# A fused two-block kernel: every second v row of its last three blocks summed on TensorE, and three output tiles finished ahead of the last block

## The chip, the cores and the metric

The kernel runs on one core of a Trainium2 chip. The metric is the device time of one execution in microseconds (us); below 0.2% a measurement of this kernel can't tell a difference from none.

## The reference

The program computes two blocks on 512 tokens of width 1024 (four tiles of 128 tokens). All but its last part is the same before and after. The last part is `peer_ffn`, followed by a norm:

```python
    sub_scores = jnp.einsum('bshpk,hpnk->bshpn', q, subkeys).astype(jnp.float32)
    top_v, top_i = lax.top_k(sub_scores, PEER_TOPK)
...
    gates = jax.nn.softmax(best_v, axis=-1).astype(h.dtype)
...
        ub = jnp.take(u, eb, axis=0)
        hid = jax.nn.gelu(jnp.einsum('tkd,td->tk', ub, xb), approximate=False) * gb
        vb = jnp.take(v, eb, axis=0)
        return jnp.einsum('tk,tkd->td', hid, vb)
...
        x = x + gate2 * peer_ffn(h2, peer_wq[l], peer_subkeys[l], peer_u[l], peer_v[l])
    return rms_norm_2(x, final_norm_w)
```

Each token picks 16 of 16,384 experts for each of 8 heads; u and v have one row of 1024 floats for each expert. So a token has 128 u rows (dot products with its own vector, GELU, gate) and 128 v rows (a weighted sum).

## The kernel before

The four token tiles go two ways. Tiles 2 and 3 are **dense**: u (`in_ut`) and v (`in_v`) are streamed whole by SP in 128 tiles of 512 KB each, through four buffers (`stream`), and TensorE multiplies all experts: the u pass (L1578), a mixing phase in which gates are placed with one-hot matmuls (L1595), and the v pass (L1603), whose sums stay in PSUM banks 0 to 3.

Tiles 0 and 1 are **gathered**: GpSimd (POOL) fetches for each expert slot the 128 rows of a token tile with an indirect DMA (L1078, 512 KB), into a ring of 8 buffers (`rows`, RING = 8). The work is a list `BLOCKS` of 32 blocks of 16 rows, one per kind, tile and head: `u` of a head, then `v` of the head before it. Blocks 25, 27 and 29 are the u blocks of tile 1, heads 5 to 7; blocks 26, 28, 30 and 31 are the v blocks of heads 4 to 7. For a u row VectorE (DVE) multiplies and sums (L2203) into one column of `hid`; after the 16 rows of a block ScalarE (ACT) takes the GELU (L931). For a v block DVE first makes 16 weights (L2207, L2208) and then adds each row times its weight to a sum in PSUM (L2215). Rows with even and odd `k` go to two sums, `row_sums(0)` in banks 4 and 5, `row_sums(1)` in banks 6 and 7, so that a row waits for the row two before it. The semaphore `row_used` counts consumed rows. A gather waits for the count that frees its buffer, eight rows back.

All orders are written out by hand: each engine runs its own list. In the u pass the table `GELU_AT` says after which streamed tile ACT takes the GELU of a head of tile 0; the rest follow after the mixing phase. Some block boundaries hold top-k work (`top_keys`) with rows taken between its steps; it ends with block 15.

The last part of the program is serial. After block 31 DVE merges the two sums of tile 1 (`sum_rows`, L2248, L2249), adds tile 0, the two dense tiles and tile 1 to the residual (L2252, L2253, L2283, L2284), ACT takes the four sums of squares (L966) and one root (L553), DVE scales the four tiles (L2290), and SP stores each (L508).

```python
                v.wait_ge(row_landed[j], 16 * count)
                v.wait_ge(row_used, TOPK * b + k - 1)
                acc = row_sums(k % 2)
```

Of the kernel before, what the change touches and what calls it, by code (L numbers as in the profile page):

```python
# [20 lines left out]
P = 128  # L21
D = 1024
# [44 lines left out]
GELU_AT = {21: 0, 40: 1, 66: 2, 91: 3, 110: 4}  # L67
# [91 lines left out]
def build_program(nc, a, out):  # L159
# [22 lines left out]
    with ExitStack() as ctx:  # L182
# [191 lines left out]
        hid = at("hid", CONST, 9, [P, SLOTS])  # L374

# [94 lines left out]
        def sync_program(sp):  # L470
# [41 lines left out]
        def scalar_program(act):  # L512
# [412 lines left out]
            def row_gelu(t, h):  # L925
# [4 lines left out]
                act.wait_ge(row_used, TOPK * (block_of("u", t, h) + 1))  # L930
                act.activation(hidg[:, TOPK * h:TOPK * h + TOPK], hid[:, TOPK * h:TOPK * h + TOPK], ACT.Gelu).then_inc(s("row_gelu"), 1)  # L931

            for n in range(NKEYS):
# [8 lines left out]
                if n == 112:  # L942
                    act.wait_ge(s("head_done"), top_done(3, PEER_HEADS - 1))
                    act.activation(gates_d[:], gates_d[:], ACT.Exp).then_inc(s("gates_exp"), 1)
            act.wait_ge(s("slots_tr"), 1)
# [16 lines left out]
            for h in range(PEER_HEADS):  # L962
                row_gelu(1, h)
            for i, t in enumerate((0, 2, 3, 1)):
                act.wait_ge(x_ready, NT * 4 + i + 1)
                act.activation(yout[:, t, :], xf[:, t, :], ACT.Square, accum_out=ssq[:, t:t + 1]).then_inc(usq_ready, 1)  # L966
            act.wait_ge(usq_ready, part_count(4, 0, NT - 1))
            root(meps)


        def gpsimd_program(pool):
# [99 lines left out]
            def gather(b, k):  # L1071
# [3 lines left out]
                if count > 1:  # L1075
                    pool.wait_ge(row_used, TOPK * b + k + 1 - RING)
# [11 lines left out]

            load_scores(0)
            load_scores(1)  # L1090
            for b, (kind, t, h) in enumerate(BLOCKS):
                if kind == "u":
                    pool.wait_ge(s("head_done"), top_done(t, h))
                for k in range(TOPK):
                    if k == RING and b == MIX_AFTER + 1:
                        pool.wait_ge(s("slots_ready"), 1)
                        for m in range(ND // 4):
                            first_hot(m)
                        load_scores(8)
                        load_scores(9)  # L1100
                    if k == TOPK // 2 and b - 1 in TOP_AFTER and TOP_AFTER[b - 1] - 2 < 12:
                        q = TOP_AFTER[b - 1] - 4 + 2
                        if q not in (8, 9) and q < 12:
                            load_scores(q)
                    gather(b, k)


        def tensor_program(pe):
# [463 lines left out]
            for n in range(NKEYS):  # L1572
# [7 lines left out]
                if n == NKEYS - 5:  # L1580
# [5 lines left out]
                    ins.then_inc(s("slots_tr"), 1)  # L1586
            pe.wait_ge(s("hg_ready"), NKEYS)
            for b in range(ND // 4):
# [7 lines left out]
                ins.then_inc(s("mix_mm"), 1)  # L1596
            pe.wait_ge(s("mixed"), ND // 4)
            for n in range(NKEYS):
# [6 lines left out]
                ins.then_inc(s("v_mm"), 1)  # L1605


        def vector_program(v):
# [583 lines left out]

            def next_row():

                b, k = divmod(rows_done[0], TOPK)
                rows_done[0] += 1
                kind, t, h = BLOCKS[b]
                c = slice(TOPK * h, TOPK * h + TOPK)
# [6 lines left out]
                if k == 0:  # L2205
                    v.wait_ge(s("row_gelu"), PEER_HEADS * t + h + 1)
                    link(v.reciprocal(grec[:, h:h + 1], gsum[:, h:h + 1]))  # L2207
                    link(v.scalar_tensor_tensor(wrow[:, c], gates_g[:, t, c], grec[:, h:h + 1], hidg[:, c], ALU.mult, ALU.mult))  # L2208
                v.wait_ge(row_landed[j], 16 * count)
                v.wait_ge(row_used, TOPK * b + k - 1)  # L2210
                acc = row_sums(k % 2)
                if h == 0 and k < 2:
# [33 lines left out]
            def sum_rows(t):  # L2246
                v.wait_ge(row_used, TOPK * (block_of("v", t, PEER_HEADS - 1) + 1))
                link(v.tensor_copy(h2_s[:, t, :], row_sums(0)))  # L2248
                link(v.tensor_tensor(h2_s[:, t, :], h2_s[:, t, :], row_sums(1), ALU.add))  # L2249

            def add_rows(t):
                link(v.tensor_tensor(h2_s[:, t, :], h2_s[:, t, :], gate2f[:], ALU.mult))  # L2252
                v.tensor_tensor(xf[:, t, :], xf[:, t, :], h2_s[:, t, :], ALU.add).then_inc(x_ready, 1)  # L2253
# [4 lines left out]
            for b, (kind, t, h) in enumerate(BLOCKS):  # L2258
# [16 lines left out]
                if (kind, h) == ("v", PEER_HEADS - 1):  # L2275
                    sum_rows(t)
            v.wait_ge(x_landed[0], 64)
            add_rows(0)
            v.wait_ge(s("v_mm"), NKEYS)
            for i in range(2):  # L2280
                acc = ps[:, 2 * i:2 * i + 2, :].rearrange("p a b -> p (a b)")
                v.wait_ge(x_ready, NT * 4 + i + 1)
                link(v.tensor_tensor(rows[0][:], acc, gate2f[:], ALU.mult))  # L2283
                v.tensor_tensor(xf[:, 2 + i, :], xf[:, 2 + i, :], rows[0][:], ALU.add).then_inc(x_ready, 1)  # L2284
            add_rows(1)

            v.wait_ge(usq_ready, part_count(4, 0, NT - 1))
# [64 lines left out]
```

## Time and profile before

| | us |
|---|---|
| median of 3 runs | 3224.68 (3223.52 to 3226.34) |
| the profiled execution, its own time | 3220.92 |
| its span (first to last instruction) | 3219.2 |
| TensorE busy | 2777.4 (86%) |
| VectorE busy | 1669.7 (52%) |
| GpSimd busy | 1317.2 (41%) |
| ScalarE busy | 904.6 (28%) |

Busy shares are means over phases that differ. The u pass takes place between about 2006 and 2497 us of the span, the mixing phase until about 2597, the v pass until about 3047; then only gathers and DVE are left, and the end. The granted clock of TensorE is 1.00 at 2.4 GHz and 0.50 at 1.2 GHz.

### The profile page before, as it was taken

To read this page: it belongs to the slowest core of one execution; us is meant where nothing else is said; L and a number is where in the kernel's file an instruction comes from. 1 tells how busy PE (TensorE), PEld (TensorE's weight loads), DVE (VectorE), ACT (ScalarE), POOL (GpSimd) and SP (SyncE) were. 2 spreads that over 40 slices of the span, in tenths; PEclk is the share of its full clock that TensorE was granted. 3 is DMA by queue.
4 is the path that set the end of the run, shared out by engine and by line. 5 is a ranking of instruction groups with operands and counts; after the bars stand their busy time and mean duration, and the time that the engine had idled before them with its cause. 6 is when DMAs were issued, how large, how long until landed. Compare 5 with 4: busy or idle time off the path is not lost.

```text
span 3219.2 us, 32518 instructions
## 1 busy us (share of the span) xinstructions
PE 2777.4 (86%) x12170; PEld 2116.9 (66%) x12170; DVE 1669.7 (52%) x3196; ACT 904.6 (28%) x1682; POOL 1317.2 (41%) x979
## 2 busy tenths in 40 slices
PE   7999997889888889999896789999978799989800
PEld 6756886668777668887775668888867644434300
DVE  1021044742124234341305637999844999756698
ACT  3255234423324333222325232111101930000000
POOL 4411434634435214434342132444344544544574
PEclk9999999989998989999998799999989999999955
DMA  4300322013223216663331032999988069999997
GB/s 152 98 1 1 98 85 79 7 33 98 72 98 118 72 40 185 192 184 120 86 99 40 1 118 82 378 391 386 367 309 334 13 249 378 406 409 409 407 387 277
DMA packets 216990, 584.37 MB, mean 182 GB/s; under 512 B 23921, under 2 KB 48642, under 8 KB 216322
## 3 DMA queue, kind: packets, MB, share of 16 engines
q1 hardware_dynamic: 137312, 301.22, 27.7%
q0 software_dynamic: 74688, 271.61, 21.7%
q10 hardware_dynamic: 4834, 9.46, 0.9%
q8 instruction: 97, 1.59, 0.2%
q14 instruction: 59, 0.48, 0.0%
HBM read 574.88 MB, written 7.35 MB: 181 GB/s over the span
## 4 chain that ended last, share of the span: by engine, by line
PE 67%; DVE 13%; DMA 9%; issue 6%; ACT 2%; POOL 2%; another core or an unknown queue 0%; SPq 0%; DVEq 0%; POOLq 0%; ACTq 0%
PE ps L1578 14%; PE ps L1144 14%; PE ps L1146 13%; PE ps L1145 13%; DMA rows<-in_v,expert 5%; DMA rows<-in_u,expert 4%; PE ps L1235 2%; DVE rows L2203 2%; POOL rows L1078 2%; DVE ps L2215 1%; PE ps L1110 1%; DVE hg L2244 1%; PE ps L1247 1%; DVE hot L2233 1%; PE ps L1222 1%
## 5 line engine op out<-in xcount | busy, mean ns | idle before, releaser
L983 POOL TENSOR_TENSOR wlo<-wraw,whi 128x1024 fp32r<-128x1024 f32 x258 | 621.3, 2415 | 991.0 <-ACT whi L533 990.8
L533 ACT ACTIVATE whi<-wraw 128x1024 fp32r<-128x1024 f32 x258 | 271.3, 1059 | 874.2 <-PE ps L1146 764.2
L1578 PE MATMUL ps<-haff,stream 128*128 128x256 f32 x2048 | 451.6, 384 | 35.0 <-issue 32.8
L1578 PEld LDWEIGHTS ps<-haff,stream 128*128 128x128 f32 x2048 | 394.3, 193 | 91.8 <-issue 34.5
L1603 PE MATMUL ps<-stream,hg 128*128 128x512 f32 x1024 | 441.6, 594 | 9.0 <-DMA stream<-in_v 8.3
L1144 PE MATMUL ps<-hhi,whi 128*128 128x512 f32 x1096 | 431.7, 394 | 18.7 <-DVE hlo L1712 6.4
L1146 PE MATMUL ps<-hhi,wlo 128*128 128x512 f32 x1096 | 429.5, 392 | 0.0
L1145 PE MATMUL ps<-hlo,whi 128*128 128x512 f32 x1096 | 429.0, 391 | 0.0
L1078 POOL DMA_INDIRECT rows<-in_v,expert x256 | 250.5, 979 | 297.4 <-DVE ps L2215 156.5
L1603 PEld LDWEIGHTS ps<-stream,hg 128*128 128x128 f32 x1024 | 195.0, 191 | 254.9 <-issue 244.9
L1078 POOL DMA_INDIRECT rows<-in_u,expert x256 | 255.9, 999 | 238.8 <-DVE hid L2203 111.7
L2215 DVE SCALAR_TENSOR_TENSOR ps<-rows,wrow,ps 128x1024 f32<-128x1024 f32 x252 | 319.5, 1290 | 64.7 <-DMA rows<-in_v,expert 51.1
L2203 DVE CUSTOM_DVE_ANT_0 rows<-rows,h_s 128x1024 f32<-128x1024 f32 x256 | 312.7, 1224 | 66.5 <-DMA rows<-in_u,expert 54.9
L1144 PEld LDWEIGHTS ps<-hhi,whi 128*128 128x128 f32 x1096 | 206.8, 189 | 64.0 <-issue 12.9
L1146 PEld LDWEIGHTS ps<-hhi,wlo 128*128 128x128 f32 x1096 | 206.4, 188 | 44.5
L1145 PEld LDWEIGHTS ps<-hlo,whi 128*128 128x128 f32 x1096 | 206.9, 189 | 43.3
L939 ACT ACTIVATE hg<-ps 128x256 f32<-128x256 f32 x128 | 49.2, 384 | 416.1 <-PE ps L1578 310.8
L931 ACT ACTIVATE hidg<-hid 128x16 f32<-128x16 f32 x16 | 3.5, 216 | 522.1 <-DVE hid L2203 480.0
L1144 PE MATMUL ps<-whi,hhi 128*128 128x512 f32 x288 | 113.1, 393 | 4.1 <-DVE xs L1840 2.2
L1146 PE MATMUL ps<-whi,hlo 128*128 128x512 f32 x288 | 112.8, 392 | 0.0
L1145 PE MATMUL ps<-wlo,hhi 128*128 128x512 f32 x288 | 112.6, 391 | 0.0
L1595 PE MATMUL ps<-hot,hot 128*128 128x128 f32 x512 | 73.6, 288 | 26.1 <-DVE hot L2237 22.5
(439 smaller groups left out, 4118.7 us busy)
## 6 DMA issues: line engine op xcount, KB each, us to landing
stream<-in_ut SPq DMA_DIRECT2D x128, 512.0 KB
stream<-in_v SPq DMA_DIRECT2D x128, 512.0 KB
wraw<-in_w_in SPq DMA_DIRECT2D x96, 512.0 KB
wraw<-in_w_ada SPq DMA_DIRECT2D x48, 512.0 KB
wraw<-in_w_gu SPq DMA_DIRECT2D x88, 256.0 KB
wraw<-in_w_down SPq DMA_DIRECT2D x22, 512.0 KB
wraw<-in_w_br_ssm SPq DMA_DIRECT2D x16, 512.0 KB
wraw<-in_w_xkv SPq DMA_DIRECT2D x16, 512.0 KB
```

The source lines that it names most:

```text
L533: act.activation(whi[:, n % WSLOTS, 0:kn, :], wraw[:, n % WSLOTS, 0:kn, :], ACT.Copy).then_inc(w_hi, 1)
L983: pool.tensor_tensor(wlo[:, n % WSLOTS, 0:kn, :], wraw[:, n % WSLOTS, 0:kn, :], whi[:, n % WSLOTS, 0:kn, :].bitcast(F32), ALU.subtract).th ...
L1078: pool.indirect_dma_start(rows[j][:], None, a[kind], bass.IndirectOffsetOnAxis(ap=expert[:, t, c:c + 1], axis=0)).then_inc(row_landed[j], 16)
L1144: pe.matmul(dst, lh, rh, start=k == 0, stop=False)
L1145: pe.matmul(dst, lh, rl, start=False, stop=False)
L1146: ins = pe.matmul(dst, ll, rh, start=False, stop=k == ktiles - 1)
L1235: ins = pe.matmul(ps[:, 3 * (h % 2) + bank, off + d:off + n], w, sb_p[:, h % 2, p_off[c]:p_off[c] + T - P * c], start=False, stop=c == 3, ...
L1578: ins = pe.matmul(ps[:, n % 2, 0:ND], stream[j][:, k, :], haff2[:, 1, k, :], start=k == 0, stop=k == KD - 1)
L1595: ins = pe.matmul(ps[:, b % 4, P * m:P * m + P], hot2[:, b % 2, m, :], hot1[:, b % 2, m, :], start=True, stop=True)
L1603: ins = pe.matmul(ps[:, 2 * i + half, :], hg[:, n, P * i:P * i + P], stream[j][:, 4 * half:4 * half + 4, :], start=n == 0, stop=n == NKEYS ...
L2203: v.tensor_tensor_reduce(rows[j][:], rows[j][:], h2_s[:, t, :], 1.0, 0.0, ALU.mult, ALU.add, hid[:, n:n + 1]).then_inc(row_used, 1)
L2215: v.scalar_tensor_tensor(acc, rows[j][:], wrow[:, n:n + 1], acc, ALU.mult, ALU.add).then_inc(row_used, 1)
```

## The change

Rows with odd `k` of blocks 28, 30 and 31 (24 rows, `PE_TAIL`) are summed on TensorE. ACT writes a 128x128 diagonal matrix of a row's weights (`diag`, a ring of 8), and two matmuls of 128x512 add diagonal times row into banks 6 and 7. All other v rows, of both tiles, go to the one sum in banks 4 and 5, so a row now waits for the row just before it. The counts of consumed rows become two: `row_used` for DVE and `pe_row_used` for TensorE.

Tile 0 and the dense tiles are added to the residual behind block 28; their squares and root follow, and they are scaled and stored behind block 30. Only tile 1 is left for the end. The order of the normed tiles becomes 0, 2, 3, 1 (`ENDS`). In `GELU_AT` head 4 moves from streamed tile 110 to 107, and head 5 is new at 118. `PE_HOLE`, a list of rows for TensorE in the mixing phase, is empty, and what depends on it does nothing.

```diff
-GELU_AT = {21: 0, 40: 1, 66: 2, 91: 3, 110: 4}
+GELU_AT = {21: 0, 40: 1, 66: 2, 91: 3, 107: 4, 118: 5}
+PE_HOLE = []
+PE_TAIL = [(b, k) for b in (28, 30, 31) for k in range(1, TOPK, 2)]
...
+DIAGS = 8
+ENDS = (0, 2, 3, 1)
...
+        def row_wait(eng, b, k):
+            if (b, k) in PE_ROWS:
+                eng.wait_ge(s("pe_row_used"), PE_ROWS.index((b, k)) + 1)
+            else:
+                eng.wait_ge(row_used, DVE_ROWS.index((b, k)) + 1)
...
+            def row_diags(mine):
+                for b, k in mine:
+                    r = PE_ROWS.index((b, k))
+                    act.wait_ge(s("wrow_ready"), PE_BLOCKS.index(b) + 1)
+                    if r >= DIAGS:
+                        act.wait_ge(s("pe_row_used"), r - DIAGS + 1)
+                    n = TOPK * BLOCKS[b][2] + k
+                    act.activation(diag[:, r % DIAGS, :], ident, ACT.Copy, scale=wrow[:, n:n + 1]).then_inc(s("diag_ready"), 1)
...
-            for h in range(PEER_HEADS):
+            for h in range(PEER_HEADS - 1):
                 row_gelu(1, h)
...
+            if PE_TAIL:
+                row_diags(PE_TAIL[:DIAGS])
+                tile_squares((0, 1, 2))
+            row_gelu(1, PEER_HEADS - 1)
...
+            row_diags(PE_TAIL[DIAGS:2 * DIAGS])
+            tile_root((0, 1, 2))
+            row_diags(PE_TAIL[2 * DIAGS:])
+            if PE_TAIL:
+                tile_squares((3,))
+            tile_root((3,))
...
-                    pool.wait_ge(row_used, TOPK * b + k + 1 - RING)
+                    row_wait(pool, *divmod(TOPK * b + k - RING, TOPK))
...
+            def row_half(r, half):
...
+                    pe.wait_ge(row_landed[j], 16 * count)
+                    pe.wait_ge(s("diag_ready"), r + 1)
+                return pe.matmul(ps[:, 6 + half, :], diag[:, r % DIAGS, :], rows[j][:, 512 * half:512 * half + 512], start=r == mine[0], stop=r == mine[-1])
...
+            for r in range(len(PE_HOLE), len(PE_ROWS)):
+                row_half(r, 0)
+                row_half(r, 1).then_inc(s("pe_row_used"), 1)
...
-                v.wait_ge(row_used, TOPK * b + k - 1)
-                acc = row_sums(k % 2)
-                if h == 0 and k < 2:
+                v.wait_ge(row_used, rows_done[0] - 1)
+                acc = row_sums(0)
+                if h == 0 and k == 0:
...
+                if b == (PE_TAIL[0][0] if PE_TAIL else len(BLOCKS) - 1):
+                    v.wait_ge(x_landed[0], 64)
+                    add_tile(0, h2_s[:, 0, :]).then_inc(x_ready, 1)
+                    add_dense()
+                if PE_TAIL and b == PE_TAIL[-1][0] - 1:
+                    scaled_out((0, 1, 2))
+            if PE_TAIL:
+                link(add_tile(1, own_sums(1)))
+                v.wait_ge(s("pe_row_used"), len(PE_ROWS))
+                add_tile(1, row_sums(1)).then_inc(x_ready, 1)
...
+            scaled_out((3,))
```

`add_tile` is two operations of 128x1024 (multiply by the gate, add to the residual), `add_dense` four, `scaled_out` the root of the tiles named and one scaling for each.

**VectorE between blocks 30 and 31.** The first piece is of before: the last row of block 30, the weights (L2207, L2208) and the first two rows of block 31.

```order
L2215 SCALAR_TENSOR_TENSOR ps<-rows_165,wrow,ps 128x1024 [waits row_used,row_landed7]
L2207 RECIPROCAL grec<-gsum 128x1 [waits row_gelu]
L2208 SCALAR_TENSOR_TENSOR wrow<-gates_g,grec,hidg 128x16 [waits dve_step]
L2215 SCALAR_TENSOR_TENSOR ps<-rows_158,wrow,ps 128x1024 [waits row_used,row_landed0,dve_step]
L2215 SCALAR_TENSOR_TENSOR ps<-rows_159,wrow,ps 128x1024 [waits row_used,row_landed1]
```

And now, from the last two rows of block 30 on (L2308 is a row, L2363 a scaling of a finished tile):

```order
L2308 SCALAR_TENSOR_TENSOR ps<-rows_162,wrow,ps 128x1024 [waits row_used,row_landed4]
L2308 SCALAR_TENSOR_TENSOR ps<-rows_164,wrow,ps 128x1024 [waits row_used,row_landed6]
L1726 TENSOR_SCALAR stat<-stat 128x3 [waits usq_ready]
L1734 RECIPROCAL stat<-stat 128x3 [waits root_out]
L1735 TENSOR_TENSOR stat<-stat 128x3 [waits dve_step]
L1736 TENSOR_TENSOR stat<-stat 128x3 [waits dve_step]
L1737 TENSOR_SCALAR stat<-stat 128x3 [waits dve_step]
L1738 TENSOR_TENSOR stat<-stat 128x3 [waits dve_step]
L2363 SCALAR_TENSOR_TENSOR yout<-xf,stat,gfin 128x1024 [waits dve_step]
L2363 SCALAR_TENSOR_TENSOR yout<-xf,stat,gfin 128x1024 x2
L2283 RECIPROCAL grec<-gsum 128x1 [waits row_gelu]
L2284 SCALAR_TENSOR_TENSOR wrow<-gates_g,grec,hidg 128x16 [waits dve_step]
L2308 SCALAR_TENSOR_TENSOR ps<-rows_158,wrow,ps 128x1024 [waits row_used,row_landed0,wrow_ready]
L2308 SCALAR_TENSOR_TENSOR ps<-rows_160,wrow,ps 128x1024 [waits row_used,row_landed2]
```

Between the two blocks now stand the root of tiles 0, 2 and 3 and their three scalings, ahead of the weights of block 31, and a block has rows of every second buffer only.

**ScalarE at its end.** Before, from the GELU of the last u block on:

```order
L931 ACTIVATE hidg<-hid 128x16 [waits row_used]
L966 ACTIVATE yout,stat<-xf 128x1024 [waits x_ready] x4
L553 ACT_TABLE_LOAD [waits root_in]
L553 ACTIVATE stat<-stat 128x4 [waits usq_ready]
```

And now, from the diagonals of block 28 (L956) on; L943 and L946 are the gate and the GELU of the last head, L962 the squares, L568 the root:

```order
L956 ACTIVATE diag<-cst,wrow 128x128 [waits wrow_ready] x8
L962 ACTIVATE yout,stat<-xf 128x1024 [waits x_ready] x3
L943 ACT_TABLE_LOAD
L943 ACTIVATE gates_g,gsum<-gates_g 128x16 [waits head_done]
L946 ACT_TABLE_LOAD
L946 ACTIVATE hidg<-hid 128x16 [waits row_used]
L956 ACTIVATE diag<-cst,wrow 128x128 [waits pe_row_used,wrow_ready] x8
L568 ACT_TABLE_LOAD [waits root_in]
L568 ACTIVATE stat<-stat 128x3 [waits usq_ready]
L956 ACTIVATE diag<-cst,wrow 128x128 [waits pe_row_used,wrow_ready] x8
L962 ACTIVATE yout,stat<-xf 128x1024 [waits x_ready]
L568 ACTIVATE stat<-stat 128x1 [waits root_in,usq_ready]
```

The diagonals of block 31 stand behind the root of the three tiles, and the last root has no table load of its own.

## Rows read from the trace of the kernel before

**Rows 1.** The page, part 2: busy share of the DMA engines in 40 slices

```profile
DMA  4300322013223216663331032999988069999997
```

**Rows 2.** Windows: us, busy of PE, PEld, DVE, ACT, POOL, clock, DMA share, GB/s

```profile
2756.00:3044.00 288.00, 279.73 (x649) 123.62 (x648) 179.86 (x215) 12.36 (x20) 133.43 (x141) 0.99 1.03 409
3044.00:3100.00 56.00, 3.03 (x8) 1.01 (x6) 54.86 (x74) 3.09 (x5) 42.69 (x44) 0.56 1.02 406
3104.00:3152.00 48.00, 0.00 (x0) 0.00 (x0) 40.70 (x57) 3.30 (x6) 36.16 (x33) 0.50 0.96 348
3160.00:3190.00 30.00, 0.00 (x0) 0.00 (x0) 29.92 (x26) 0.00 (x0) 20.54 (x22) 0.50 1.02 411
```

**Rows 3.** Timeline of blocks 28 to 30: start, us, engine, line, idle before

```profile
3097.62 0.97 POOL L1078 DMA_INDIRECT rows<-in_v,expert  x1 [0.30 <-issue]
...
3103.71 1.29 POOL L1078 DMA_INDIRECT rows<-in_v,expert  x1 [2.57 <-issue]
...
3109.72 0.23 DVE L2208 SCALAR_TENSOR_TENSOR wrow<-gates_g,grec,hidg 128x16 f32<-128x16 f32 x1 [4.19 <-remote]
...
3129.04 2.05 POOL L1078 DMA_INDIRECT rows<-in_u,expert  x1 [0.30 <-issue]
...
3152.46 0.94 POOL L1078 DMA_INDIRECT rows<-in_v,expert  x1 [0.30 <-issue]
```

**Rows 4.** The same timeline: row products of block 29, end to end

```profile
3130.21 1.22 DVE L2203 CUSTOM_DVE_ANT_0 rows<-rows,h_s 128x1024 f32<-128x1024 f32 x1
...
3131.36 1.22 DVE L2203 CUSTOM_DVE_ANT_0 rows<-rows,h_s 128x1024 f32<-128x1024 f32 x1
```

**Rows 5.** The chain that ended last, in order of time: start, us, what

```profile
3186.01 7.10 DMA rows<-in_v,expert
```

**Rows 6.** Timeline of the end, DVE, ACT and the stores of SP

```profile
3196.97 1.23 DVE L2252 TENSOR_TENSOR h_s<-h_s,gate2f 128x1024 f32<-128x1024 f32 x1
3198.23 1.23 DVE L2253 TENSOR_TENSOR xf<-xf,h_s 128x1024 f32<-128x1024 f32 x1
...
3206.99 1.06 ACT L966 ACTIVATE yout<-xf 128x1024 f32<-128x1024 f32 x1 [1.24 <-DVE xf L2253]
...
3208.42 1.28 ACT L553 ACT_TABLE_LOAD   x1 [0.28 <-DVE stat L1640]
...
3210.96 4.87 DVE L2290 SCALAR_TENSOR_TENSOR yout<-xf,stat,gfin 128x1024 f32<-128x1024 f32 x4
3212.27 3.92 SPq L508 DMA_DIRECT2D out<-yout  x4
```

**Rows 7.** Timeline of DVE: v rows summed at two places

```profile
2335.55 15.67 DVE L2215 SCALAR_TENSOR_TENSOR ps<-rows,wrow,ps 128x1024 f32<-128x1024 f32 x13
...
3064.90 20.15 DVE L2215 SCALAR_TENSOR_TENSOR ps<-rows,wrow,ps 128x1024 f32<-128x1024 f32 x16
```

**Rows 8.** Windows with TensorE idle, starting and partly busy

```profile
1775.00:1780.00 5.00, 3.87 (x33) 3.33 (x32) 0.69 (x1) 0.22 (x1) 0.00 (x0) 0.50 0.02 3
2450.00:2460.00 10.00, 4.41 (x11) 3.51 (x12) 9.91 (x18) 0.77 (x2) 7.63 (x6) 0.50 1.03 412
2460.00:2470.00 10.00, 10.00 (x48) 8.81 (x47) 4.93 (x8) 1.15 (x3) 8.48 (x6) 1.00 1.02 407
2510.00:2520.00 10.00, 7.79 (x56) 6.71 (x56) 10.00 (x21) 9.77 (x28) 5.26 (x7) 1.00 0.01 2
```

**Rows 9.** The page, part 5: matmuls of 128x512, f32

```profile
L1603 PE MATMUL ps<-stream,hg 128*128 128x512 f32 x1024 | 441.6, 594 | 9.0 <-DMA stream<-in_v 8.3
```

**Rows 10.** Timeline of ACT: activations of 128x128

```profile
2498.48 0.70 ACT L954 ACTIVATE hot<-cst,slot_n 128x128 f32<-128x128 f32 x2
```

**Rows 11.** Timeline: DVE's two waits and one stretch of PE, u pass

```profile
2379.50 61.63 PE L1578 MATMUL ps<-haff,stream 128*128 128x256 f32 x272 [9.56 <-issue]
...
2427.45 0.16 DVE L2207 RECIPROCAL grec<-gsum 128x1 f32<-128x1 f32 x1 [49.11 <-ACT hidg L931]
...
2497.82 0.69 DVE L2233 TENSOR_TENSOR hot<-cst,slot_t 128x512 f32<-128x512 f32 x1 [21.62 <-ACT slot_t L946]
```

More of the change, by code:

```diff
@@ L944, in scalar_program @@
                     act.activation(gates_d[:], gates_d[:], ACT.Exp).then_inc(s("gates_exp"), 1)
+                if n == NKEYS - 2 and PE_HOLE:
+                    row_diags(PE_HOLE[:DIAGS])
             act.wait_ge(s("slots_tr"), 1)
@@ L961, in scalar_program @@
                 row_gelu(0, h)
-            for h in range(PEER_HEADS):
+            for h in range(PEER_HEADS - 1):
                 row_gelu(1, h)
[L964 to L968, printed above, removed]
+            if PE_TAIL:
+                row_diags(PE_TAIL[:DIAGS])
+                tile_squares((0, 1, 2))
+            row_gelu(1, PEER_HEADS - 1)
+            if not PE_TAIL:
+                tile_squares((0, 1, 2, 3))
+            row_diags(PE_TAIL[DIAGS:2 * DIAGS])
[4 more added lines that the diff above has]
+            tile_root((3,))
         def gpsimd_program(pool):
@@ L1087, in first_hot, with hole_diag, gather_next @@
                 ins.then_inc(s("hot1_pool"), 1)
+            def hole_diag(r):
+                b, k = PE_HOLE[r]
+                pool.wait_ge(s("pe_row_used"), r - DIAGS + 1)
+                n = TOPK * BLOCKS[b][2] + k
+                pool.tensor_scalar(diag[:, r % DIAGS, :], ident, wrow[:, n:n + 1], None, ALU.mult).then_inc(s("diag_ready"), 1)
+            gathered = [0]
+            def gather_next():
+                b, k = divmod(gathered[0], TOPK)
+                if k == 0 and BLOCKS[b][0] == "u":
+                    pool.wait_ge(s("head_done"), top_done(*BLOCKS[b][1:]))
+                gathered[0] += 1
+                gather(b, k)
+            late = 1 if PE_HOLE else 0
             load_scores(0)
             load_scores(1)
-            for b, (kind, t, h) in enumerate(BLOCKS):
-                if kind == "u":
-                    pool.wait_ge(s("head_done"), top_done(t, h))
+            for b in range(len(BLOCKS)):
                 for k in range(TOPK):
@@ L1586, in tensor_program @@
                     ins.then_inc(s("slots_tr"), 1)
+            def row_half(r, half):
+                b, k = PE_ROWS[r]
+                mine = [n for n, (c, _) in enumerate(PE_ROWS) if BLOCKS[c][1] == BLOCKS[b][1]]
+                j, count = row_count(b, k)
+                if half == 0:
+                    pe.wait_ge(row_landed[j], 16 * count)
+                    pe.wait_ge(s("diag_ready"), r + 1)
+                return pe.matmul(ps[:, 6 + half, :], diag[:, r % DIAGS, :], rows[j][:, 512 * half:512 * half + 512], start=r == mine[0], stop=r == mine[-1])
             pe.wait_ge(s("hg_ready"), NKEYS)
@@ L1596, in tensor_program @@
                 ins.then_inc(s("mix_mm"), 1)
+                if PE_HOLE and b % 4 == 1:
+                    row_half(b // 4, 0)
+                if PE_HOLE and b % 4 == 3:
+                    row_half(b // 4, 1).then_inc(s("pe_row_used"), 1)
             pe.wait_ge(s("mixed"), ND // 4)
@@ L2262, in vector_program @@
                     top_keys(*TOP_ORDER[2 * q + 1], between=next_row)
-                while rows_done[0] < TOPK * (b + 1):
+                while rows_done[0] < len(DVE_ROWS) and DVE_ROWS[rows_done[0]][0] <= b:
                     next_row()
```

101 lines of the change are left out of this document (66 added, 35 removed).

## Prediction

> **What bounds the kernel now.** I read the page first, then the windows of the last third, then the timeline of the last 120 us and the chain. The page's slices [rows 1] show the DMA engines full (9 tenths) in six of the last eight: TensorE has most of the busy time, yet from the v pass on it isn't what the end waits for. The windows say how full [rows 2]: 409 GB/s in the v pass with the stream, 406 to 411 GB/s when only gathers are left, with DVE busy all the time too (54.86 of 56 us) and POOL close behind. A gather is 524,288 bytes, so at 409 GB/s the **pace** is 1.28 us a row. DVE's own pace is 1.15 us a u row [rows 4] and 1.205 us a v row where it has a store of landed rows (15.67 us for 13) [rows 7], so both fit under the gathers, barely. One stretch falls off: 348 GB/s between 3104 and 3152 us [rows 2]. The timeline shows what stands there [rows 3]: POOL idle for 2.57 us with no named cause, DVE idle for 4.19 us with none either, and gathers that take 2.05 us on POOL instead of 0.94 while DVE multiplies rows end to end. From the first gather of block 28 (3097.62) to the fifth of block 30 (3152.46) are 36 steps; at pace 46.1 us, in fact 54.8: 8.7 us lost. Then comes the serial end. The last gather is issued at 3186.01 and lands 7.10 us later [rows 5], at 3193.1; the span ends at 3219.2, **26.1 us** later, with DVE, ACT and stores in turn [rows 6].
>
> So a row taken from DVE isn't worth 1.2 us: the gathers' pace stays. The change can gain in the serial end, and in stops between gathers.
>
> **The serial end, after.** Counted from the last landing. DVE's own last row landed one pace earlier, so its sum is ready at about zero. Its half of tile 1: two operations at 1.26 us, start to start (3196.97 to 3198.23) [rows 6], 2.5 us. Meanwhile TensorE adds the last row: the v pass shows 441.6 us for 1024 matmuls [rows 9], 0.431 each (128 tiles of four in the code, so each counts twice); a row here is two matmuls in the code, so four times 0.431, 1.72 us at full clock and 3.45 at half. It hides at full clock; at half it adds 0.9. I take 0.5. Then DVE adds TensorE's half, 2.5. From there the last square (3206.99) to the first scaling (3210.96) took 4.0 us before, of which 1.28 is a table load [rows 6]; the root's table is now loaded earlier and only squares and copies follow it, so 2.7. One scaling, a quarter of 4.87, 1.2. The last store, from the end of the scalings (3210.96 + 4.87 = 3215.83) to the end of the span, 3.4. Sum 12.8 instead of 26.1: **-13.3 us**.
>
> **Three stores moved under the gathers.** They are 512 KB each and fall into block 31, where the DMA engines are full: 3 x 1.28, **+3.8 us**. They were part of the 26.1.
>
> **Stops between gathers, after.** (a) Behind block 28 DVE does six operations of 128x1024 before the next u row: 6 x 1.26 = 7.6 us. Queued behind them are the 16 products of block 29, and POOL waits for those with the buffers. They then run end to end, 16 x 1.15 = 18.4, so DVE ends the block 26.0 us after block 28, where pace would be 20.5. The ring alone forgives this: the gather that waits for the last product (the eighth row of block 30, the 24th from here) goes out at 26.0, an unqueued 512 KB transfer took 3.4 us (the store above), and it is due at 24 x 1.28 = 30.7. But while products run end to end a gather took 2.05 + 0.30 us instead of 1.28 [rows 3, 4]. Over 18.4 us that is 8 gathers instead of 14, 6 x 1.28 = 7.7 us; over none of it, 0. I take 5, nearer the upper row, since here the products do run end to end, less what is queued ahead (7.10 us from issue to landing is 5.5 gathers) [rows 5]. (b) Behind block 30 DVE does a root (with its table load) and three scalings, 2.7 + 3.7 = 6.4 us; behind them wait the weights of block 31 and, on them, ACT's diagonals, and on those TensorE's rows. By then five rows have landed, of eight, and the ring holds: 1 (0 to 3). (c) Stops without a name, like the 2.57 and 4.19: 3 (0 to 7). Sum 9, against 8.7 lost before: **+0.3 us** (-8.7 to +9).
>
> **What hides.** ACT's 24 diagonals: activations of this size take 0.35 [rows 10], 8 us in all, beside idle ACT. A block has eight of them, 2.8 us, beside 20.5 us of gathers. TensorE's 24 rows need 1.72 us of every 2.56; at half clock 3.45, too much. The rows show 0.50 after idling and 1.00 in the next window once busy without gaps, and 1.00 held at 7.79 us of 10; but also 0.50 at 3.87 of 5 [rows 8]. A TensorE that falls behind is busy without gaps, so I expect it to rise within each burst. The Trainium skill, "TensorE: Matmul & The Clock Gate", Part 1, says that the throttled state is the default and activity releases it; by that the first rows of both bursts cost 3.45 too, which the sum already allows for.
>
> **One sum instead of two.** A v row now waits for its predecessor: like linked operations, its 1.29 plus 0.03, 1.32 us instead of 1.205. Rows between steps of top-k work, and rows that wait for a landing, don't feel it. In block 26, sixteen rows in 20.15 us [rows 7], it would put DVE 1.0 us behind. I take half, **+0.5 us** (0 to 27, all 232 rows).
>
> **GELU_AT: nothing.** DVE's wait of 49.11 us for head 4 gets three streamed tiles shorter, 3 x 3.6 = 10.9 us, but DVE then waits 21.62 us for the mixing phase, which follows the u pass [rows 11]. The u pass is TensorE's; the same gathers compete with the same stream, earlier. If TensorE weren't the cover, the 10.9 would count.
>
> Sum: -13.3 + 3.8 + 0.3 + 0.5 = **-8.7 us**. The profiled execution took 3220.9, 3.8 less than the median of the three; against that it becomes 3212.2, and against the median 3224.7 **3216.0**.
>
> **Rivals.**
> 1. *Gathers stopped by DVE* (0.16). The adds and scalings stop POOL as the products do, and (a) is full: 2.7 more there, 2 more at (b), 1.3 more at the six adds: -2.7, 3222. For: 2.05 us beside products. Against: 0.94 beside the sums. The Trainium skill, "SBUF — State Buffer", Who interferes with whom, says that a DVE instruction with two SBUF inputs contends with a GpSimd instruction that reads SBUF; by that rule three of the six adds (the residual's), the gate times tile 0's sum, and the three scalings each cost a gather's second too.
> 2. *The stops go* (0.16). Those of before arose from a full DVE; now it has slack in blocks 28, 30 and 31. Only 1 us of the 9 remains: -16.7, 3208. For: the unnamed stops can't be tied to code. Against: the 7.6 us are put in front of u rows.
> 3. *TensorE stays at half clock* (0.05). Block 31's eight rows start at about 7.6 us behind block 30 and take 27.6, until 35.2; the forecast ends there at 20.5 + 3.8 + 2.5 = 26.8. +8.4, so -0.3, 3224. For: 0.50 at 3.87 of 5. It decides if the clock is 0.50 throughout.
> 4. *The single sum sets the pace* (0.05), the case on the other side. 232 rows x 0.115 = 26.7 us on DVE; if all is exposed, 26.2 more than I took: +17.5, 3242. It decides where more than about 58% is exposed, (6.4 + 8.7 + 0.5) / 26.7. For: DVE at 54.86 of 56. Against: in the v pass DVE is busy 179.86 of 288 us [rows 2].
>
> **How the numbers follow.** The forecast gets 0.58; its own range is 3211.5 to 3220. About 0.2% (6.4 us) is what a measurement of this kernel can tell from no change, so the border is 3218.2: of the 0.58, 0.50 are faster and 0.08 the same. Faster: 0.50 + 0.16 = 0.66. Same: 0.08 + 0.16 + 0.05 = 0.29. Slower: 0.05. The range takes in rivals 1 and 2: 3207 to 3223, leaving out rivals 3 and 4 and the ends of the stops.
>
> **What would show it.** Right: last landing to end of span near 13 us; the last landing at about 3197 to 3200 of the span (3193.1 + 3.8 + 0.3 + 0.5 is 3197.7); stores within block 31; gathers near 2 us in block 29; v rows 1.32 apart where they run end to end; TensorE at 1.00 in part of each burst. Wrong: a last landing before 3190 (stops were DVE's), or behind 3205; waits of POOL for TensorE's rows; DVE busy without gaps in the v pass.

## The result, and the profile after

The changed kernel takes 3184.39 us (median of six, 3181.0 to 3186.78), the kernel before beside it 3223.38: ratio **0.9877** (0.9864 to 0.989), 39 us less. The forecast was 3216.0, range 3207 to 3223: the sign was right and the size far off. The profiled execution took 3187.04 us, its span is 3185.3, 33.9 less than the span before.

The page's slices of the changed kernel, to be read beside [rows 1]:

```profile
DMA  4300332003233215564331023699999079999998
GB/s 154 94 7 1 93 93 60 27 23 97 73 103 102 100 33 172 176 194 132 86 95 66 1 80 113 266 390 393 384 362 409 8 296 380 404 409 409 403 357 295
```

A slice is 80 us. Ahead of the mixing phase (the 0) the DMA row reads 999988 before and 99999 after: the two slices from 2334 to 2495 us, in which the engines had been idle at times, are full now (2309 to 2469). So the first place to look isn't the tail. The starts of the gathers, one row per place, say where the time goes. First the kernel before: the first gather of block 0 and of block 13, the first behind the mixing phase (blocks 28 and the last gather are in [rows 3, 5]).

```profile
2018.80 1.03 POOL L1078 DMA_INDIRECT rows<-in_u,expert  x1 [0.30 <-issue]
...
2622.32 0.94 POOL L1078 DMA_INDIRECT rows<-in_u,expert  x1 [2.74 <-DVE ps L2215]
```

The same gathers of the changed kernel: block 0, then (block 13 starts at 2585.41) block 28 and the last one.

```profile
2021.79 1.03 POOL L1123 DMA_INDIRECT rows<-in_u,expert  x1 [0.30 <-issue]
...
3069.44 0.94 POOL L1123 DMA_INDIRECT rows<-in_v,expert  x1 [0.30 <-issue]
...
3166.37 0.94 POOL L1123 DMA_INDIRECT rows<-in_v,expert  x1 [0.30 <-issue]
```

| stretch, by the starts of gathers | before, us | after, us | difference |
|---|---|---|---|
| start of span to block 0 | 2018.8 | 2021.8 | +3.0 (nothing of the change lies here) |
| block 0 to 13: u pass, mixing | 603.5 | 563.6 | **-39.9** |
| block 13 to 28 | 475.3 | 484.0 | +8.7 |
| block 28 to the last gather | 88.4 | 96.9 | +8.5 |
| last gather to end of span | 33.2 | 18.9 | -14.3 |
| sum | 3219.2 | 3185.3 | -33.9 |

**The u pass.** Timeline of TensorE before, from 2340 us; the row at 2379.50 with its 9.56 us stands in [rows 11].

```profile
2339.74 12.47 PE L1578 MATMUL ps<-haff,stream 128*128 128x256 f32 x57
2364.66 5.28 PE L1578 MATMUL ps<-haff,stream 128*128 128x256 f32 x16 [12.45 <-issue]
...
2455.59 24.66 PE L1578 MATMUL ps<-haff,stream 128*128 128x256 f32 x103 [10.48 <-issue]
```

And after, the whole pass up to its last four tiles in one row:

```profile
2014.81 430.18 PE L1647 MATMUL ps<-haff,stream 128*128 128x256 f32 x1984 [2.21 <-ACT stg L935]
```

TensorE stood still for 32.8 us in four pieces (0.29 us is the fourth) and now doesn't stop. Its busy time in the pass falls too, from 451.6 to 444.2 us, as matmuls behind a stop ran at the lower clock (0.50 in 2450 to 2460 us [rows 8]); together that is the 40 us of the table. What it waited for is seen in the DMA view of 2350 to 2380 us: queue, packets, MB, share; then issues. Before:

```profile
q0 software_dynamic: 3095, 11.26, 93.9%
q1 hardware_dynamic: 288, 1.05, 8.7%
...
stream<-in_ut SPq DMA_DIRECT2D x2, 512.0 KB
```

After, the same 30 us:

```profile
q0 software_dynamic: 2163, 7.86, 65.4%
q1 hardware_dynamic: 1217, 4.42, 36.9%
...
stream<-in_ut SPq DMA_DIRECT2D x9, 512.0 KB
```

q0 carries the gathers, q1 the streamed tiles. In both the engines move 410 GB/s; before, the gathers took nearly all of it and the stream got 35 GB/s, where TensorE needs a tile of 512 KB every 3.5 us (430.18 us for 124 tiles), 151 GB/s. In the windows TensorE is busy for 7.99 of 30 us at a mean granted clock of 0.74 (before), for 30 at 1.00 (after).

```profile
2350.00:2380.00 30.00, 7.99 (x28) 6.20 (x27) 24.80 (x36) 0.77 (x2) 22.57 (x22) 0.74 1.03 410
```

```profile
2350.00:2380.00 30.00, 30.00 (x141) 26.41 (x140) 20.12 (x25) 3.46 (x9) 18.03 (x17) 1.00 1.03 410
```

What differs ahead of it is the pace at which DVE frees buffers. After, from the timeline: fourteen v rows whose starts are 1.39 us apart, and gathers that follow every 1.39 us, waiting for DVE each time. Before, 13 rows took 15.67 us [rows 7], starts 1.20 apart, and gathers went out 1.25 us apart (2338.35, 2339.60, 2340.85). This is the pace with which the two kernels enter the 30 us above. Within them rows land late and the gathers wait more: POOL starts 21 before and 16 after.

```profile
2338.54 19.39 DVE L2308 SCALAR_TENSOR_TENSOR ps<-rows,wrow,ps 128x1024 f32<-128x1024 f32 x14
...
2341.49 0.95 POOL L1123 DMA_INDIRECT rows<-in_v,expert  x1 [0.45 <-DVE ps L2308]
2342.88 0.95 POOL L1123 DMA_INDIRECT rows<-in_v,expert  x1 [0.45 <-DVE ps L2308]
```

**Behind the v pass.** Timeline of the changed kernel, blocks 26 and 27: sixteen v rows, then products of u rows, then a gather.

```profile
3029.28 22.17 DVE L2308 SCALAR_TENSOR_TENSOR ps<-rows,wrow,ps 128x1024 f32<-128x1024 f32 x16
...
3051.36 1.22 DVE L2295 CUSTOM_DVE_ANT_0 rows<-rows,h_s 128x1024 f32<-128x1024 f32 x1
...
3052.50 1.22 DVE L2295 CUSTOM_DVE_ANT_0 rows<-rows,h_s 128x1024 f32<-128x1024 f32 x1
...
3055.99 1.98 POOL L1123 DMA_INDIRECT rows<-in_u,expert  x1 [0.30 <-issue]
```

A row every 1.39 us is more than the 1.28 us of a gather, so rows pile up; then the products run end to end, 1.14 to 1.15 us apart, and gathers take 1.98 us instead of 0.94. Before, the products of block 27 were 1.277 apart (each waited for its landing) and the gathers took 0.94 to 1.00, but for one of 1.55 and one of 1.29. This costs 7.4 us between block 26 and block 28. The same happens behind block 28, where the six operations stand:

```profile
3102.27 1.23 DVE L2350 TENSOR_TENSOR xf<-xf,yout 128x1024 f32<-128x1024 f32 x1
3102.61 1.70 POOL L1123 DMA_INDIRECT rows<-in_u,expert  x1 [3.09 <-remote]
...
3106.89 1.98 POOL L1123 DMA_INDIRECT rows<-in_u,expert  x1 [0.30 <-issue]
```

And in block 31 POOL stops for 3.50 us with no engine named (the timeline says "remote"):

```profile
3151.63 1.96 POOL L1123 DMA_INDIRECT rows<-in_v,expert  x1 [3.50 <-remote]
```

Windows of the changed kernel that answer to [rows 2], 35 us earlier for the first and 28 to 32 for the second, since the same rows pass there: DMA moves 367 and 331 GB/s where it was 406 and 348. The granted clock is 0.57 in the third row (the start of TensorE's rows of block 31, after 5.29 us without a matmul), and 1.00 in the fourth.

```profile
3009.00:3065.00 56.00, 2.29 (x6) 0.74 (x4) 52.42 (x71) 3.09 (x5) 42.37 (x39) 0.56 0.97 367
3072.00:3124.00 52.00, 17.42 (x32) 6.16 (x32) 37.44 (x51) 8.98 (x19) 39.20 (x32) 0.70 0.92 331
...
3155.00:3160.00 5.00, 5.00 (x7) 2.12 (x8) 3.21 (x3) 1.79 (x7) 2.81 (x3) 0.57 0.96 303
...
3160.00:3173.00 13.00, 10.43 (x22) 3.47 (x20) 6.16 (x5) 0.00 (x0) 5.63 (x6) 1.00 0.94 378
```

**The end**, to be read beside [rows 6]: the last row on TensorE, the last add, the square, the scaling.

```profile
3173.23 1.98 PE L1664 MATMUL ps<-rows,diag 128*128 128x512 f32 x4 [0.51 <-DMA rows<-in_v,expert]
...
3177.09 1.23 DVE L2355 TENSOR_TENSOR xf<-xf,yout 128x1024 f32<-128x1024 f32 x1
...
3178.35 1.06 ACT L962 ACTIVATE yout<-xf 128x1024 f32<-128x1024 f32 x1 [21.55 <-DVE xf L2355]
...
3180.98 1.28 DVE L2363 SCALAR_TENSOR_TENSOR yout<-xf,stat,gfin 128x1024 f32<-128x1024 f32 x1
```

From the last landing (3173.2) to the end of the span are 12.1 us, 26.1 before.

### The profile page after: what moved, and what is told of

Same layout as the page of the kernel before. It is cut to its first block, busy times and chain, and to the rows that moved or that the text cites. A ratio compares the mean times of both kernels' runs of the same rounds, so it can differ in the third digit from the quotient of the medians.

```text
span 3185.3 us, 32732 instructions
## 1 busy us (share of the span) xinstructions
PE 2827.0 (89%) x12266; PEld 2136.9 (67%) x12266; DVE 1644.8 (52%) x3177; ACT 911.8 (29%) x1707; POOL 1319.7 (41%) x979
## 3 DMA queue, kind: packets, MB, share of 16 engines
q8 instruction: 98, 1.61, 0.2%
## 4 chain that ended last, share of the span: by engine, by line
PE 67%; DVE 14%; DMA 10%; issue 5%; ACT 3%; POOL 2%; DVEq 0%; ACTq 0%; SPq 0%; POOLq 0%
PE ps L1647 14%; PE ps L1213 13%; PE ps L1215 13%; PE ps L1214 13%; DMA rows<-in_v,expert 5%; DMA rows<-in_u,expert 4%; POOL rows L1123 2%; PE ps L1304 2%; DVE ps L2308 2%; PE ps L1179 2%; DVE hg L2337 1%; DVE hot L2326 1%; PE ps L1316 1%; PE ps L1291 1%; DVE rows L2295 1%
## 5 line engine op out<-in xcount | busy, mean ns | idle before, releaser
L1647 PE MATMUL ps<-haff,stream 128*128 128x256 f32 x2048 | 444.2, 380 | 2.2 <-ACT stg L935 2.2
L2308 DVE SCALAR_TENSOR_TENSOR ps<-rows,wrow,ps 128x1024 f32<-128x1024 f32 x230 | 297.0, 1291 | 106.2 <-DMA rows<-in_v,expert 95.5
L1664 PE MATMUL ps<-rows,diag 128*128 128x512 f32 x96 | 52.5, 682 | 111.4 <-DMA rows<-in_v,expert 104.4
L946 ACT ACTIVATE hidg<-hid 128x16 f32<-128x16 f32 x16 | 3.4, 216 | 508.5 <-DVE hid L2295 458.6
L1664 PEld LDWEIGHTS ps<-rows,diag 128*128 128x128 f32 x96 | 18.8, 214 | 145.1 <-DMA rows<-in_v,expert 121.2
```

Of the source, the lines that this page charges most:

```text
L1647: ins = pe.matmul(ps[:, n % 2, 0:ND], stream[j][:, k, :], haff2[:, 1, k, :], start=k == 0, stop=k == KD - 1)
L1664: return pe.matmul(ps[:, 6 + half, :], diag[:, r % DIAGS, :], rows[j][:, 512 * half:512 * half + 512], start=r == mine[0], stop=r == mine[-1])
L2308: v.scalar_tensor_tensor(acc, rows[j][:], wrow[:, n:n + 1], acc, ALU.mult, ALU.add).then_inc(row_used, 1)
```

## The experiments

"Block 13" below is the start of its first gather less that of block 0, set against the same in the kernel before (603.5 us): what the u pass gained. Ratios are against the kernel before of the same chip, with their intervals.

### Which edit frees the u pass

Theory S: the slower v row. Theory G: the GELU times. Four kernels on one chip.

**b_wait1**, the kernel before with the wait alone:

```diff
-                v.wait_ge(row_used, TOPK * b + k - 1)
+                v.wait_ge(row_used, TOPK * b + k)
```

> The kernel before with one edit: a v row waits for the row directly before it instead of the one two back; both sums stay. Theory S (the slower v row, 1.39 us instead of 1.205 where rows run end to end, holds the gathers back during the u pass and so leaves the stream its share): the u pass loses its stalls and takes about 445 us instead of 485, mixing ends about 37 us earlier, and 10 us or so are given back behind the v pass, since a DVE that has fallen behind runs its products end to end: 3190 to 3205 us. Theory G (the two new GELU times did it): DVE is only slower, 3223 to 3240 us.

3192.11 us, 0.9914 (0.9893 to 0.9934). Block 13: -40.5. This one edit gives the whole gain of the u pass. Block 26 to 28 then costs 7.3 us, as in the change, so both effects come from this wait.

**b_gelu**, the kernel before with the change's `GELU_AT`:

> The kernel before with GELU_AT of the change alone (head 4 after tile 107, head 5 after tile 118). Theory S: TensorE's first stall, near 2352 us, comes before that table differs and stays; the time stays within 6 us of before, 3217 to 3229 us. Theory G: the gathers are spread over DVE's former wait of 49 us, the u pass takes about 445 us and the time is 3183 to 3192 us.

3217.84 us, 0.9994 (0.9981 to 1.0007). Block 13: -5.1.

**a_gelu_old**, the changed kernel with `GELU_AT` of before:

> The changed kernel with GELU_AT of before. Theory S: the u pass stays at about 445 us, the time at 3184 to 3190 us. Theory G: the u pass goes back to 485 us, the time to 3215 to 3225 us. If the two share it, between.

3183.13 us, 0.9891 (0.9871 to 0.9911). Block 13: -40.6.

**a_two_t0**, the changed kernel, two sums for tile 0:

```diff
-                v.wait_ge(row_used, rows_done[0] - 1)
-                acc = row_sums(0)
+                v.wait_ge(row_used, rows_done[0] - (2 if t == 0 else 1))
+                acc = row_sums(k % 2 if t == 0 else 0)
...
```

> The changed kernel with two alternating sums and the wait two back for the v rows of tile 0, which are those of the u pass; tile 1 keeps the single sum and TensorE's rows. Theory S: v rows of tile 0 are 1.205 us apart again, the stream is starved near 2350 us, TensorE stalls by 30 to 40 us: 3215 to 3225 us. Theory G: nothing changes in the u pass, 3180 to 3186 us.

3218.56 us, 0.9997 (0.9985 to 1.001). Block 13: -11.1. TensorE stops again, for 21.4 us in all, and nothing is left of the change's gain. All four speak for S. The -11.1 is more than the -5 that G's edit brings alone; what makes up the rest isn't parted here. Neither number is firm: each is of one execution, and those of a kernel that starves its stream differ by over 10 us (b_gelu 3212.54 to 3226.24, a_two_t0 3210.93 to 3223.01).

### Is it DVE's row or the gathers' pace?

**b_pad**, the kernel before, both sums kept; POOL gets a small memset (`pad`, 128x64) behind each of 64 gathers:

```diff
                     gather(b, k)
+                    if 8 * TOPK + 8 <= TOPK * b + k < 12 * TOPK + 8:
+                        if pads[0]:
+                            pool.wait_ge(s("padded"), pads[0])
+                        pool.memset(pad[:], 0.0).then_inc(s("padded"), 1)
+                        pads[0] += 1
...
```

> The kernel before, both sums and the wait two back kept; POOL only gets a small memset (128x64) behind each of the 64 gathers from the ninth of block 8 to the eighth of block 12, so that gathers can't follow each other every 1.25 us. This parts the pace of the gathers from the speed of DVE's rows. If the pace is what starved the stream, TensorE's stalls of 12.45, 9.56 and 10.48 us go or shrink, and the mixing phase starts 20 to 40 us earlier: 3180 to 3200 us. If it is the dependence of DVE's rows itself, or a pad too short to matter, the u pass stays at 485 us: 3217 to 3224 us.

3220.59 us, 1.0004 (0.9984 to 1.0023). Block 13: +2.7. The memset took 0.167 us, most of it in a gap that was there: the gathers stood 1.275 apart. The edit was too small to decide; it does say that 1.275 still starves the stream: 1.45 MB in 2350 to 2380 us, and 34.4 us of stops of TensorE.

**b_pad2**, `pad` of 128x192:

> The pad run again with a memset three times as long (128x192 instead of 128x64), since the first one only moved the gathers from 1.25 to 1.275 us apart, still under the 1.28 us in which one is transferred. Now they should be 1.38 to 1.42 apart, as behind the single sum, while DVE keeps both sums and its 1.205 us. If the pace of the gathers is what starves the stream: TensorE's stalls go, the mixing phase starts 35 to 41 us earlier, 3179 to 3190 us. If DVE's rows themselves matter: 3217 to 3230 us.

3189.72 us, 0.9875 (0.9826 to 0.9924). Block 13: -30.6. The timeline shows gathers 1.39 apart while DVE's rows still take 1.21 us each:

```profile
2339.89 6.05 DVE L2222 SCALAR_TENSOR_TENSOR ps<-rows,wrow,ps 128x1024 f32<-128x1024 f32 x5
2340.40 0.27 POOL L1111 MEMSET pad<- 128x192 f32 x1
2340.83 0.95 POOL L1079 DMA_INDIRECT rows<-in_v,expert  x1 [0.16 <-issue]
2341.78 0.27 POOL L1111 MEMSET pad<- 128x192 f32 x1
2342.22 0.95 POOL L1079 DMA_INDIRECT rows<-in_v,expert  x1 [0.16 <-issue]
```

TensorE's stops shrink from 32.8 to 8.0 us (2.27, 3.51 and 2.24). In 2350 to 2380 the stream gets 3.26 MB, between the 1.05 and 4.42 above. So the pace is enough as a cause; DVE's wait works through it. 10 us of the gain are missing, since POOL's pad doesn't yield where rows land late, while a waiting DVE does: that last part is argued, not shown.

### What the wait costs later

**b_wait1_t0**, the kernel before, the stricter wait for tile 0 alone (`- (t == 1)` in place of `- 1`):

> The kernel before; only the v rows of tile 0 (those of the u pass, and blocks 12 to 16) wait for the row directly before them; tile 1 keeps the wait two back. The theory that the slower v row helps in the u pass and hurts behind the v pass (products end to end in block 27, 6 to 7 us): the gathers are 40 us ahead at block 13 and stay 38 to 40 us ahead until the last: 3181 to 3186 us, 7 us below the run with the wait in both tiles. If block 27's stop has another cause, 3190 us or more.

3182.97 us, 0.9891 (0.9864 to 0.9917). Block 13: -39.1; the first gather of block 28 is as far ahead, -39.7. The stop of block 27 belongs to tile 1's slow rows. One edited line is as fast as the whole change.

**a_no_tail**, the changed kernel with `PE_TAIL = []`, on the same chip:

> The changed kernel with an empty PE_TAIL: single sum and new GELU times stay, all v rows are DVE's, everything after the last block is serial. Expected from the terms that the traces show: u pass as in the change, the end again some 24 us instead of 12, and 10 us less lost in blocks 29 to 31: 3186 to 3193 us, so the whole tail part of the change is worth 2 to 8 us. If the tail part is worth its 13.3 - 3.8 of the prediction, 3194 us or more.

3185.24 us, 0.9896 (0.987 to 0.9922). The change has 0.9877 (0.9864 to 0.989), measured apart from it: TensorE's rows and the early tiles are worth 1 us by the times and 6 by the ratios, whose intervals overlap, so no gain is shown for them, though they take 14 us off the end. From block 28 to the last gather it needs 84.5 us, the change 96.9.

**a_spread**, the changed kernel with its operations between rows:

```diff
-                    add_tile(0, h2_s[:, 0, :]).then_inc(x_ready, 1)
-                    add_dense()
-                if PE_TAIL and b == PE_TAIL[-1][0] - 1:
-                    scaled_out((0, 1, 2))
...
+            extra[(28, 0)] = first
+            extra[(28, 2)] = lambda: summed(0)
...
+            extra[(28, 10)] = lambda: summed(3)
+            extra[(30, 4)] = roots_in
+            extra[(30, 6)] = lambda: finish_root(rstd[:, 0:3], meps[:, 0:3])
+            extra[(30, 8)] = lambda: scale(0)
+            extra[(30, 10)] = lambda: scale(1)
+            extra[(30, 12)] = lambda: scale(2)
```

> The changed kernel with the six operations that stood behind block 28 put one by one between the DVE rows of that block, and the root and three scalings between the rows of block 30. If they cost time because DVE then has a backlog and runs the products of block 29 end to end, block 29 loses its gathers of 2.3 us (5 to 7 us) and block 31 its waits of 3 and 1.3 us: 3173 to 3180 us. If gathers are slowed by whatever DVE does, wherever it stands: 3182 to 3187 us.

3174.12 us, 0.9867 (0.984 to 0.9893), 11 us under a_no_tail on the same chip. Timeline of block 28: operations between two rows, in what was DVE's idle time. The gather that starts beside the add (L2372, both inputs in SBUF) takes 1.79 us; the one beside the multiplication by the gate (L2370, one input in PSUM) keeps its 0.94.

```profile
3082.74 1.22 DVE L2372 TENSOR_TENSOR xf<-xf,yout 128x1024 f32<-128x1024 f32 x1
...
3082.98 1.79 POOL L1123 DMA_INDIRECT rows<-in_v,expert  x1 [0.30 <-DVE ps L2308]
...
3084.05 1.29 DVE L2308 SCALAR_TENSOR_TENSOR ps<-rows,wrow,ps 128x1024 f32<-128x1024 f32 x1
...
3085.07 0.94 POOL L1123 DMA_INDIRECT rows<-in_v,expert  x1 [0.30 <-issue]
3085.25 1.22 DVE L2370 TENSOR_TENSOR yout<-ps,gate2f 128x1024 f32<-128x1024 f32 x1
```

Blocks 28 and 29 take 43.6 us (50.8 in the change, 44.0 without the tail part): in one piece the six operations had cost 7, if the stop of 3.09 us within block 29 is theirs, and some 4 if it isn't (an ordinary gap is 0.30). Gathers of these two blocks are 2.8 us over 0.94 each in sum, 7.9 in the change; in block 29 none is over 1.01 us.

### What is left in blocks 28 to 31

**a_spread_late**: SP waits for the last gather's landing before it stores anything.

```diff
+            sp.wait_ge(row_landed[j], 16 * count)
             for i in range(NT):
```

> The run with the spread operations, and the stores of the three finished tiles wait until the last gather has landed. If the three stores cost their 3 x 1.28 us among the gathers, the last landing comes 3.8 us earlier and, since the serial end has 12 us without a transfer, nothing is paid there: 3169 to 3172 us. If the wait in block 31 comes from the scalings and not from the stores: 3173 to 3178 us.

3175.52 us, 0.9831 (0.9783 to 0.9879). No gain by the time; the ratio is 11 us better than a_spread's, but on another chip and with intervals that overlap, so the trace has to tell. From block 30 to the last gather 44.3 us instead of 44.8. The stop at the end of block 30 is there before any store:

```profile
3137.64 0.94 POOL L1125 DMA_INDIRECT rows<-in_v,expert  x1 [4.25 <-remote]
```

**a_best**: a_spread; tile 1 has two sums up to block 26, merged in block 28, and tile 0 is added in block 22.

```diff
+                two = t == 1 and b < 28
+                v.wait_ge(row_used, rows_done[0] - (2 if two else 1))
+                acc = row_sums(k % 2 if two else 0)
...
+                    link(v.tensor_copy(yout[:, 1, :], row_sums(1)))
...
+                link(v.tensor_tensor(row_sums(0), row_sums(0), yout[:, 1, :], ALU.add))
```

> The run with the spread operations; tile 1's v rows up to block 26 again use two sums and wait two back, the second sum is merged into the first between rows of block 28, and tile 0 is added in block 22. If the stop of 7 us in block 27 comes from the single sum (rows 1.39 apart, a backlog, products end to end, gathers 2.3 us apart), it goes: 3166 to 3170 us. If it has another cause: 3172 to 3177 us.

3173.68 us, 0.9828 (0.9781 to 0.9876). The stop in block 27 is gone (block 28 starts 40.8 us ahead, 34.0 in a_spread), and yet nothing is seen of it in the time: in block 28 POOL now stops for 3.34 us, and at the last gather the lead is 35.1, against 34.1.

```profile
3067.15 1.76 POOL L1123 DMA_INDIRECT rows<-in_v,expert  x1 [3.34 <-issue]
```

**a_best_late**: both.

> The run before with the late stores as well. If both terms add: 3162 to 3166 us, over 20 us below the changed kernel.

3173.92 us, 0.9831 (0.9784 to 0.9878). The same as a_best; the terms don't add.

**a_scale_end**: a_spread, the three scalings behind the last row of all.

> The run with the spread operations, but the three scalings stand behind the last row of all, so that none is near block 30. If the scalings make the stop of 3.8 us behind the fourteenth gather of block 30, it goes, the last gather is issued 4 to 5 us earlier, and the serial end gets 3.7 us (scalings) plus up to 4 us (stores) longer: 3173 to 3178 us, but with the last gather near 3149 of the span. If TensorE's rows or something else make it, it stays and the time is 3178 to 3183 us.

3178.23 us, 0.9845 (0.9826 to 0.9865). The last gather is 36.6 us ahead (34.1 in a_spread), and the end 3.7 us longer. The stop stays where it was, with no scaling near it:

```profile
3131.54 0.94 POOL L1123 DMA_INDIRECT rows<-in_v,expert  x1 [4.06 <-remote]
```

**a_scale_31**: a_spread, the scalings behind rows 2, 6 and 10 of block 31.

> The run with the spread operations, with the scalings behind the rows 2, 6 and 10 of block 31 instead of 8, 10 and 12 of block 30. If the stop comes from three scalings among rows that then run end to end, it goes, and the time is 3169 to 3172 us; if scalings stop POOL wherever they stand, the stop moves into block 31 and the time stays at 3173 to 3176 us.

3177.21 us, 0.9836 (0.9816 to 0.9856). Now the stop (3.48 us) is in block 31, behind its fifth gather, the place that it has in the change. By itself that would speak for the scalings, as expected above; a_scale_end, where the stop stays without them, speaks against. **What stays open:** a stop of 3.1 to 4.3 us that comes once or twice in blocks 28 to 31 of ten of the sixteen kernels here (2.57 us already before [rows 3]), and changes place with edits elsewhere. It falls on five gathers only: the fourth of block 28, the eighth of block 29, the sixteenth of block 30, the sixth and ninth of block 31. It is neither the stores' nor, by a_scale_end, the scalings'. In a_spread the timeline names TensorE for it, but the row whose buffer that gather takes had started on TensorE at 3124.52, and the gather starts at 3132.95. While it lasts the DMA engines still run at 410 GB/s (3147 to 3152 in the change), and only then fall off (303 in 3155 to 3160), so its price may be below its length. Nor does it need TensorE's rows: b_pad2, which has none, stops for 3.31 us in block 28, while a_no_tail has no stop over 1.5 us from block 28 on. Nor is the end the only place: a stop of 2.74 or 2.75 us, with no engine named, stands ahead of the tenth gather of block 6 in all sixteen.

## Why the prediction was right or wrong

- **The sign** was luck. Behind the mixing phase, where the forecast had its -8.7, before and after differ by +2.9 us; all of the gain lies in the u pass, to which it gave nothing. The last landing came at 3173.2 us, below the 3190 that the text names as a sign of being wrong, but not for the reason that it names there (stops of DVE's making).
- **The serial end**, 12.8 us forecast, 12.1 measured: right, each step within 0.5 us (adds 3173.31 to 3178.3, 5.0 where 5.5 stood with the 0.5 for TensorE; then 2.6 to the scaling, 1.28, and 3.0 for the store).
- **"GELU_AT: nothing"**: right within the noise (0.9994 alone; without it the change has 0.9891). But the sentence in it, **"The u pass is TensorE's; the same gathers compete with the same stream, earlier"**, is the step that failed. It was written beside a row that shows TensorE waiting for 9.56 us in that pass [rows 11], and that wait was never followed to the DMA queues. The length of the u pass hung on the share of the DMA engines that the stream got (35 GB/s in 2350 to 2380 us, where 151 were needed), and the change altered the gathers' pace: 40 us.
- **One sum instead of two**, +0.5 us: wrong in size and in sign. The rows are 1.39 us apart, not 1.32, and the term asked only what a slower DVE costs, never what it stops taking. Shown: -40 us in the u pass (b_wait1), +7 behind the v pass. The two border numbers were in the text: 1.205 us a row and 1.28 us a transfer. Even its own 1.32 moves DVE from one side of the 1.28 to the other, and that should have been read as a change of who sets the gathers' pace, wherever rows run end to end.
- **Rival 4** named the edit that mattered ("The single sum sets the pace"), at +17.5 us; it does set the pace, and where a second queue wants the same engines, that is the gain. The price had the wrong sign.
- **Six operations behind block 28**, 5 taken of 0 to 7.7: blocks 28 and 29 are 7 us longer (50.8 against 43.6 and 44.0), of which up to 2.8 is the unnamed stop, for which the forecast had a term of its own. That leaves 4 to 7 us, and the 5 taken lies within.
- **Three stores**, +3.8 us: not seen. Held back, they gave 0.5 us (a_spread_late) and 1.0 (a_best_late, from block 30 to the last gather in 44.7 instead of 45.7 us). They may fit into time that POOL's stop leaves to the engines; that is argued, not shown.
- **Stops without a name**, 3 us: there is one of 3.5 us in block 31 and one of 3.09 in block 29. At full length they are twice the term, within its 0 to 7; what they cost isn't parted, and the cause is open.
- **TensorE's rows and clock**: as forecast, 0.50 to 0.57 in the windows in which a burst starts, 1.00 behind it, where a row takes 1.98 us (1.72 forecast). POOL waited for TensorE once, 1.61 us, which the text had as a sign of being wrong. Rival 3 is out. By the Trainium skill, "TensorE: Matmul & The Clock Gate", Part 1, the throttled state is the default and activity releases it. The trace agrees: 0.57 where the burst of block 31 starts, 1.00 behind it.
- **Rival 1**, gathers stopped by DVE's adds: right in kind. It isn't products end to end as such that hold a gather, but what runs when it starts. Behind 3045 us of their spans the sixteen traces hold 1311 gathers; all but 14 last, within 0.06 us, 0.94 us plus what is then left, less 0.13, of a running DVE operation whose inputs both lie in SBUF: a product, an add to the residual, a scaling. The 14 start within 0.1 us of such an operation's start. Beside rows and gates that read PSUM a gather keeps its 0.94. In block 27 before, the gathers started some 0.17 us ahead of a product's end; in the change, 0.05 us behind its start, and took 1.98. Beside the six adds they took 1.48, 0.95 and 1.70 us, beside the scalings once 1.96: 2.3 us in all, where the rival had 3.3. The Trainium skill, "SBUF — State Buffer", Who interferes with whom, says that a DVE instruction with two SBUF inputs contends with a GpSimd instruction that reads SBUF. The trace agrees, as the 1.79 and the 0.94 us in a_spread show.

The parts of the change set against each other, by gathers: -40 (wait, u pass), +7 (wait, block 27), +7 (six operations, the stop in block 29 included), +5.5 (blocks 30 and 31: 46.1 us to the last gather against 40.6 in a_no_tail), -4 (block 28 on, a_no_tail against before), -14 (end). That is -38.5, against the -36.9 of the table from block 0 on.

## What to carry to other kernels

When two queues share the DMA engines, look at each engine wait of the compute pass and ask for the bytes per queue in that window. A gather loop that issues faster than its transfers are served (here 1.25 us against 1.28) can leave a stream 35 of 410 GB/s, and a wait that made each row, and so each gather, a tenth of a microsecond later gave 40 us back. Put work for an engine into its gaps rather than in one piece at a boundary: the same six operations cost 4 to 7 us in a piece and next to nothing between rows. A slower loop is judged against the pace of its neighbour, not by its own sum of added time.

## What was unexpected in the hardware

The sharing is not even, and a tenth of a microsecond turns it: gathers 1.275 us apart (b_pad) left the u pass as it was, 1.385 apart (b_pad2) took 24.8 of 32.8 us of stops away, with the engines at 410 GB/s in both. What lies between the two paces wasn't measured. A v row that waits for its direct predecessor started 1.39 us after it, 0.10 above its own 1.29, where the linked operations of the end are 0.03 above theirs. And a gather is held for what is left of the DVE operation that it starts under, which made 1.98 us of 0.94.
